# New inputs of a projection written chunk by chunk during the last slot of the product before it

## The diff under test

In the last slot of the old product, after each weight unit q of the new product's first slot, ScalarE waits until TensorE has used unit q of the old product and writes input chunks 4q to 4q+3; VectorE writes their low parts after its own weight unit q. The old product's last block is taken from PSUM between VectorE's units 2 and 3, where before it was taken after four or eight of the input chunks. After `out0` and `out1` ScalarE also waits for the residual additions that make xT, the last two chunks for the last one. The numbers of casts, subtractions and matmuls are unchanged.

```diff
@@ -1344,17 +1344,25 @@
                     up(cnt, "hi")
                     if beside:
                         beside(n + q)
-            def gemm(stage, then=None, lead=False, block=None, more={}, beside=None, unrolled=0):
+            def gemm(stage, then=None, lead=False, block=None, more={}, beside=None, unrolled=0, turn=None):
 
                 kper, rounds = kper_of(stage), GEMM[stage][1]
                 if lead:
                     high_parts(stage, 0, kper)
+                def last_slot(s):
+
+                    def after_unit(n):
+                        if beside and n < 4 * first:
+                            beside(n)
+                        if turn:
+                            turn(n - 4 * s)
+                    high_parts(then, 0, kper_of(then), after_unit, 4 * s)
                 first = unrolled * NS
                 for s in range(first):
                     if s + 1 < rounds * NS:
                         high_parts(stage, s + 1, kper, beside, 4 * s)
                     elif then:
-                        high_parts(then, 0, kper_of(then), beside, 4 * s)
+                        last_slot(s)
                     if block:
                         block(0, s)
                 left = rounds - unrolled
@@ -1367,6 +1375,8 @@
                 for s in range(first, first + NS if left else first):
                     if s < first + NS - 1:
                         high_parts(stage, NS * (left - 1) + s + 1, kper)
+                    elif then and turn:
+                        last_slot(s)
                     elif then:
                         high_parts(then, 0, kper_of(then))
                     if block:
@@ -1375,6 +1385,25 @@
             def gained(src, n, k, c0, c1):
                 for c in range(c0, c1):
                     nc.scalar.activation(xH[:, c, 0:n], src[:, c, 0:n], ACT.Copy, scale=gcol(k)[:, c:c + 1]).then_inc(s_x_hi, 1)
+            def unit_used(stage, q):
+
+                act.wait_ge(s_unit_done, 4 * (GEMM[stage][2] - 1) + q + 1)
+            def gained_after(stage, k):
+
+                def turn(q):
+                    unit_used(stage, q)
+                    gained(xT, T, k, 4 * q, 4 * q + 4)
+                return turn
+            def gained_behind(stage, k):
+
+                def turn(q):
+                    unit_used(stage, q)
+                    act.wait_ge(s_acc_free, BLOCKS[stage] - NS * GEMM[stage][1] + min(2 * q + 2, NS * GEMM[stage][1] - 1))
+                    gained(xT, T, k, 4 * q, 4 * q + 4 if q < 3 else KC - 2)
+                    if q == 3:
+                        act.wait_ge(s_acc_free, BLOCKS[stage])
+                        gained(xT, T, k, KC - 2, KC)
+                return turn
 
             def rows_read(stage):
 
@@ -1415,11 +1444,9 @@
                         root(rstd, T)
                     if l == 0 and n == 6:
                         root(rstdm, MEM)
-                gemm(f"mem{l}", then="kv" if l else "ua", beside=norms, unrolled=1)
-                act.wait_ge(s_unit_done, 4 * GEMM[f"mem{l}"][2])
                 if l:
                     act.wait_ge(s_acc_free, BLOCKS["down01"])
-                gained(xT, T, GKV if l else GMIX[0], 0, KC)
+                gemm(f"mem{l}", then="kv" if l else "ua", beside=norms, unrolled=1, turn=gained_after(f"mem{l}", GKV if l else GMIX[0]))
             def memory_rows(l):
 
                 def turned(n):
@@ -1487,11 +1514,6 @@
                 turn(16)
                 sample_exps(128, 2 * NC4)
             def ffn(l):
-                act.wait_ge(s_unit_done, 4 * GEMM[f"out{l}"][2])
-                act.wait_ge(s_acc_free, BLOCKS[f"out{l}"] - 1)
-                gained(xT, T, GFFN[l], 0, KC - 2)
-                act.wait_ge(s_acc_free, BLOCKS[f"out{l}"])
-                gained(xT, T, GFFN[l], KC - 2, KC)
                 def norms(n):
                     if n == 2:
                         root(rstd, T)
@@ -1516,12 +1538,10 @@
             sample_memory()
             rows_read("cmem0")
             mixed_high("out0")
-            gemm("out0", then="up00")
+            gemm("out0", then="up00", turn=gained_behind("out0", GFFN[0]))
             ffn(0)
             memory(1)
-            gemm("kv", then="ub", beside=memory_rows(1), unrolled=1)
-            act.wait_ge(s_unit_done, 4 * GEMM["kv"][2])
-            gained(xT, T, GMIX[1], 0, KC)
+            gemm("kv", then="ub", beside=memory_rows(1), unrolled=1, turn=gained_after("kv", GMIX[1]))
 
             act.wait_ge(s_gate_sum, up(cnt, "gate_sum"))
             nc.scalar.activation(gate[:, :], gate[:, :], ACT.Exp, scale=-1.0).then_inc(s_exps, 1)
@@ -1604,7 +1624,7 @@
                     nc.scalar.activation(SX[0:DB, 0:NC12], SX[0:DB, 0:NC12], ACT.Exp, scale=SCALE).then_inc(s_sample_exps, 1)
             act.wait_ge(s_value_tile, SIDE_T)
             mixed_high("out1")
-            gemm("out1", then="up10")
+            gemm("out1", then="up10", turn=gained_behind("out1", GFFN[1]))
             ffn(1)
             root(rstd, T)
             for q in range(4):
@@ -1736,42 +1756,58 @@
                 dve.wait_ge(s_sc_ready, up(cnt, "sc_ready"))
                 return (cnt["sc_ready"] - 1) % 2
 
-            def low_parts(stage, s, kper, beside=None, n=0):
+            def low_parts(stage, s, kper, beside=None, n=0, qs=range(4)):
 
                 for q, (raw, hi, lo) in enumerate(slot_units(stage, 0, s, kper)):
+                    if q not in qs:
+                        continue
                     dve.wait_ge(s_hi, up(cnt, "hi"))
                     v.tensor_tensor(lo, raw, hi.bitcast(F32), ALU.subtract).then_inc(s_split, 1)
                     if beside:
                         beside(n + q)
-            def gemm(stage, block, per=1, then=None, lead=False, steps=0, more={}, beside=None, unrolled=0, last=None):
+            def gemm(stage, block, per=1, then=None, lead=False, steps=0, more={}, beside=None, unrolled=0, turn=None):
 
                 kper, (g0, rounds, _) = kper_of(stage), GEMM[stage]
                 if lead:
                     low_parts(stage, 0, kper)
-                def taken(i, s, end=False):
+                def taken(i, s):
                     if s % per == per - 1:
                         dve.wait_ge(s_unit_done, 4 * (i * NS + g0 + s + 1))
-                        if end and last:
-                            last()
                         block(i, s, 2 * ((s // per) % 2))
+                def last_slot(i, s):
+
+                    def after_unit(n):
+                        if beside and n < 4 * first:
+                            beside(n)
+                        if turn:
+                            turn(n - 4 * s)
+                    low_parts(then, 0, kper_of(then), after_unit, 4 * s, range(3))
+                    taken(i, s)
+                    low_parts(then, 0, kper_of(then), after_unit, 4 * s, (3,))
                 first, left = unrolled * NS, rounds - unrolled
                 for s in range(first):
+                    if s + 1 == rounds * NS and turn:
+                        last_slot(0, s)
+                        continue
                     if s + 1 < rounds * NS:
                         low_parts(stage, s + 1, kper, beside, 4 * s)
                     elif then:
                         low_parts(then, 0, kper_of(then), beside, 4 * s)
-                    taken(0, s, s + 1 == rounds * NS)
+                    taken(0, s)
                 if left > 1:
                     with rounds_of(dve, cnt, left - 1, {"hi": 4 * NS, "acc_free": NS // per, "dve_step": steps, **more}) as i:
                         for s in range(first, first + NS):
                             low_parts(stage, s + 1, kper)
                             taken(i, s)
                 for s in range(first, first + NS if left else first):
+                    if s == first + NS - 1 and turn:
+                        last_slot(left - 1, s)
+                        continue
                     if s < first + NS - 1:
                         low_parts(stage, s + 1, kper)
                     elif then:
                         low_parts(then, 0, kper_of(then))
-                    taken(left - 1, s, s == first + NS - 1)
+                    taken(left - 1, s)
 
             def rms(dst, n):
                 b = sc_take()
@@ -1791,6 +1827,8 @@
                     dve.wait_ge(s_x_hi, up(cnt, "x_hi"))
                     v.scalar_tensor_tensor(xL[:, c, 0:n], src[:, c, 0:n], gcol(k)[:, c:c + 1], xH[:, c, 0:n].bitcast(F32),
                                            ALU.mult, ALU.subtract).then_inc(s_h_ready, 1)
+            def low_of_x(k):
+                return lambda q: split_x(xT, T, k, 4 * q, 4 * q + 4)
             def mixed_low(stage):
                 dve.drain().then_inc(s_mixed, 1)
                 def group(q):
@@ -1821,8 +1859,7 @@
                     v.tensor_tensor(m[:, 2 * (s % 2):2 * (s % 2) + 2, :], acc[:, b:b + 2, 0:MEM], bc(rstdm[:, 0:MEM], 1, 2), ALU.mult).then_inc(s_acc_free, 1)
```

(15 more changed lines are left out.)

## The computation

```python
mem_kv_p = jnp.stack([mem_kv_proj(mem_prompt, g_mem[l], w_mem_kv[l]) for l in range(DEPTH)])
...
h = rmsnorm(x, g_mix[l])
u = h @ w_in_a[l]            # layer 0; layer 1: w_in_b, and shared_kv: rmsnorm(x, g_kv) @ w_kv
...                          # pooling or attention gives z, memory attention gives mo
x = x + jnp.concatenate([z, mo], -1) @ w_out[l]
x = x + swiglu(rmsnorm(x, g_ffn[l]), w_gu[l], w_down[l])
```

## Baseline

| | |
|---|---|
| median of 3 executions | 3586.99 us (3562.49 to 3618.56) |
| the profiled execution, time and span | 3598.23 us, 3596.4 us |
| mean granted TensorE clock | 0.941 |
| TensorE matmul busy | 3429.7 us (95%) |
| VectorE busy | 1960.7 us (55%) |
| ScalarE busy | 1255.0 us (35%) |
| chain that ended last | PE 88%, DVE 5%, issue 2%, ACT 2% |

### Its profile

How to read it: one execution, slowest core, us unless ns; L and a number is a source line. 1 busy time by engine, 2 the same in 40 slices (tenths; PEclk the granted TensorE clock), 3 DMA queues, 4 the chain that set the end, 5 groups by cost and what they waited for, 6 DMA issues and landing times.

```text
span 3596.4 us, 61909 instructions
## 1 busy us (share of the span) xinstructions
PE 3429.7 (95%) x25611; PEld 3292.8 (92%) x25611; DVE 1960.7 (55%) x2599; ACT 1255.0 (35%) x1831; POOL 535.9 (15%) x574
## 2 busy tenths in 40 slices
PE   5999999999999999899999999999999999999997
PEld 5989999999999899888888888888889999999996
DVE  5634687746775646524232232433245877557864
ACT  4422433334333534224333332111123433333332
POOL 0000000000000000201255562366530000000000
PEclk8987999999999999869999997799789999999998
DMA  6534677667766555502655555566556666567753
GB/s 202 181 117 141 187 209 189 181 222 210 190 187 208 180 176 173 181 34 62 159 146 152 155 167 146 140 173 172 148 149 182 171 178 181 175 188 180 187 161 97
DMA packets 635123, 596.63 MB, mean 166 GB/s; under 512 B 20446, under 2 KB 579498, under 8 KB 634295
## 3 DMA queue, kind: packets, MB, share of 16 engines
q1 hardware_dynamic: 590239, 432.87, 42.3%
q0 software_dynamic: 44720, 161.43, 15.5%
HBM read 586.59 MB, written 25.08 MB: 170 GB/s over the span
## 4 chain that ended last, share of the span: by engine, by line
PE 88%; DVE 5%; issue 2%; ACT 2%; DMA 1%; PEld 1%; another core or an unknown queue 1%; SPq 0%; PEldq 0%; POOL 0%; DVEq 0%; ACTq 0%; POOLq 0%
PE acc L713 20%; PE acc L714 19%; PE acc L715 19%; PE acc L1094 4%; PE sc L1133 4%; PE acc L1150 4%; PE acc L1096 3%; PE acc L1095 3%; PE tp L1086 3%; PE acc L1115 2%; PE sc L1052 1%; PE sc L1058 1%; DVE wL L1743 1%; DVE kTL L2134 1%
## 5 line engine op out<-in xcount | busy, mean ns | idle before, releaser
L713 PE MATMUL acc<-xH,wH 128*128 128x264 f32 (+1 forms) x4480 | 1283.3, 286 | 39.9 <-DVE xL L1792 30.9
L714 PE MATMUL acc<-xL,wH 128*128 128x264 f32 (+1 forms) x4480 | 1276.5, 285 | 0.0
L715 PE MATMUL acc<-xH,wL 128*128 128x264 f32 (+1 forms) x4480 | 1275.5, 285 | 0.0
L1743 DVE TENSOR_TENSOR wL<-wraw,wH 128x1024 fp32r<-128x1024 f32 (+2 forms) x816 | 910.0, 1128 | 656.9 <-ACT wH L1343 651.0
L1343 ACT CAST wH<-wraw 128x1024 fp32r<-128x1024 f32 (+2 forms) x816 | 785.1, 964 | 1202.8 <-PE acc L715 1119.4
L713 PEld LDWEIGHTS acc<-xH,wH 128*128 128x128 f32 x4480 | 850.4, 190 | 42.5 <-issue 42.1
L714 PEld LDWEIGHTS acc<-xL,wH 128*128 128x128 f32 x4480 | 851.1, 190 | 0.2
L715 PEld LDWEIGHTS acc<-xH,wL 128*128 128x128 f32 x4480 | 848.7, 189 | 0.0
L2134 DVE TENSOR_TENSOR kTL<-tp,kTH 128x512 fp32r<-128x512 f32 x256 | 176.8, 692 | 602.3 <-ACT kTH L1557 494.9
L713 PE MATMUL acc<-hidH,wH 128*128 128x264 f32 x1408 | 400.9, 285 | 8.5 <-DVE wL L1743 8.5
L715 PE MATMUL acc<-hidH,wL 128*128 128x264 f32 x1408 | 400.4, 284 | 0.0
(11 more groups left out here) (339 smaller groups left out, 3581.1 us busy)
## 6 DMA issues: line engine op xcount, KB each, us to landing
wraw<-in_w_gu SPq DMA_DIRECT2D x176, 1024.0 KB, 8.8
wraw<-in_w_down SPq DMA_DIRECT2D x64, 768.0 KB, 6.4
wraw<-in_w_down SPq DMA_DIRECT2D x64, 640.0 KB, 5.6
wraw<-in_w_out SPq DMA_DIRECT2D x32, 1024.0 KB, 8.1
wraw<-in_w_kv SPq DMA_DIRECT2D x24, 1024.0 KB, 6.9
wraw<-in_w_mem_kv SPq DMA_DIRECT2D x16, 1024.0 KB, 6.6
wraw<-in_w_in_a SPq DMA_DIRECT2D x16, 1024.0 KB, 7.3
ring<-in_cache_mem_kv SPq DMA_DIRECT2D x32, 512.0 KB, 11.4
```

The source lines that it names most:

```text
L713: mmul(o, wh[:, k, m, :], high(kk), start=first, stop=False)
L714: mmul(o, wh[:, k, m, :], low(kk), start=False, stop=False)
L715: mm = mmul(o, wl[:, k, m, :], high(kk), start=False, stop=last)
L1743: v.tensor_tensor(lo, raw, hi.bitcast(F32), ALU.subtract).then_inc(s_split, 1)
```

## A guess before measuring

The prediction took the kernel as bound by TensorE almost throughout. Four changes of input, each 4.1 us idle plus 1.7 us of clock, sum to 23 us, from 3587 to 3564 us, range 3540 to 3592 us.

## On the chip

New time over old: 0.9937, so faster.

With the change the kernel takes 3562.43 us, the median of 19 runs (3547.04 to 3595.05); the kernel before takes 3592.71 us in 19 runs (3562.49 to 3618.56). The ratio is 0.9937, with a 95% interval of 0.9912 to 0.9962: 22.6 us faster (14 to 32 us by the interval). It is not the quotient of the medians, which lie 30.3 us apart; the means lie 23.7 us apart, and all that follows goes by the ratio.

What follows compares the result with a forecast made beforehand.

Steps and rivals of the forecast that it cites:

- Four waits of 4.1 us: At four changes of input, TensorE's idle time before the new product's first matmul would go, 16.4 us together.
- two for the memory inputs: TensorE's waits for the memory inputs, 11.4 us and about 3 us, would not be touched by the change.
- The change from kv to ub: At this fifth change of input, gate matmuls already keep TensorE busy for 5.98 us, so nothing would be gained.
- the 5.98 us of the prediction: Time the gate matmuls were read to keep TensorE busy during the change of input from kv to ub.
- 1.7 us of clock on top: After each of the four waits, lowered clock costs 15 matmuls, some 1.7 us, read from 4 us after mem1's wait.
- no new wait: In the last slot VectorE needs 2.93 us a unit, ScalarE 2.6, TensorE about 2.7; chunks would still come in time.
- the prediction had 2.7: TensorE's time for a unit of 24 matmuls, about 2.7 us, taken from 36 matmuls in 4 us.
- The way to a slower kernel: Saved time returns as lower clock elsewhere while ScalarE and VectorE let weight units come late: about 3600 us; slower, chance 0.02.

## Afterwards

### Why the prediction was right

The kernel before wrote all sixteen input chunks of a new product only after the old product's last unit, so TensorE stood still at each change of input. The change lets ScalarE and VectorE write the chunks as the old units are used up, and TensorE goes on without a stop: its waits for these inputs fell from 30.9 us in six to 14.1 us in two. These 16.8 us, with the clock that each stop had cost, estimated at 7.8 us in all, are the main cause of the gain: 24.0 us over the changed stretches of the trace, 22.6 us in the runs (ratio 0.9937, 0.9912 to 0.9962). The forecast was 23 us.

- Four waits of 4.1 us, 16.4 us, would go, and two for the memory inputs stay. Right: 16.8 us are gone. With only the two changes of input after the out projections made, two waits of 4.1 us were back (23.2 us in four), and only the stretches with the changed places gained, 6.6 and 5.7 us.
- The change from kv to ub would gain nothing, as the gate matmuls cover it. Right: that stretch took 119.3 us before and 119.2 us after. The gate matmuls cover even more than was read: they run for 7.2 us; the 5.98 us of the prediction are what its window, which ended at 1401 us, held of them.
- Each wait costs 1.7 us of clock on top. Right in kind, and in size in part by luck. The 1.7 us came from a window of 4 us at a granted clock of 0.5 after mem1, but there the clock stayed down until 1257.2 us, 6.0 us of TensorE's work. Behind the four waits TensorE worked at the lower clock for 4.7, 3.4, 6.0 and 3.2 us. At 0.220 us from one matmul to the next instead of 0.121, this is an estimated loss of 2.1, 1.5, 2.7 and 1.4 us, 1.9 us on the mean: the prediction cut the longest of the four short and took the rest for its equals. The stretches agree: they gained 6.6, 5.7, 7.1 and 4.5 us, on the mean 1.9 us beyond the 4.1 us of idle time. Singly they agree less well, because a spell of lowered clock elsewhere in a stretch adds to it (the one early in out0 to up00 was at 0.55 over 80 us with the change, at 0.57 before). With the waits filled by useless matmuls the granted clock stayed at 1.00 where it had been 0.69 to 0.74, and 18 more waits of 3.2 us cost 5.1 us each.
- The Trainium skill, "TensorE: Matmul & The Clock Gate", section Terms, puts the penalty of a stretch at half clock at half of its length. The traces here are a little milder: matmuls start 0.220 us apart at a granted clock of 0.5 and 0.121 us apart at 1.00, a loss of 0.45. The same page of the Trainium skill, section "HAM oscillation — how this bites in real kernels", has a kernel that pays for the falling clock anew at each repeated wait; here it was lowered after 17 of the 18 waits that were added to the kernel before.
- VectorE and ScalarE, now with the old product's last slot to keep up with, would bring no new wait. Right: VectorE takes 2.93 us for a unit and its chunks, TensorE 2.8 to 2.9 us for a unit (the prediction had 2.7, from a row that counts matmuls reaching into its window), the last chunks were ready at 110.1 us, 4 us before TensorE came to them, and TensorE's waits for weights were 9.6 us in all against 10.2 us. If only the first four chunks are written early, waits of 1.3 to 2.4 us come up at the second unit; so the later chunks do have to be early as well, though they count for less.
- The way to a slower kernel, a chip that takes the gain back as a lower clock elsewhere, did not happen: the mean granted clock was 0.944 over 19 runs with the change and 0.942 over 19 of the kernel before. In the profiled execution an unchanged stretch of 1170 us did take 11.0 us more at a clock of 0.88 instead of 0.90, but it took 1148 and 1153 us in two kernels that hold the change in part, and runs of one kernel differ in the same way: the kernel after ranges from 3545.3 us at 0.949 to 3593.3 us at 0.935.

### What to carry to other kernels

Where one buffer of inputs serves two products in turn, free it unit by unit: TensorE reads the new product's first chunks first, so these are the ones that have to be written before the old product ends, and the rest can follow at the pace at which it uses them. Price a stop of TensorE at more than its idle time, and count the matmuls behind it until the clock is back up, at several stops and not at one; here 4.1 us idle cost 6.0 us, and 3.2 us cost 5.1 us, both on the mean. When the run-to-run spread is larger than the effect, measure the stretches between instructions that both kernels share, and look at the granted clock in each before its difference is put down to the change.

### What the runs showed of the hardware

- The granted clock fell also around idle gaps shorter than the 4.1 us at issue. After 1.3 us it stayed at 1.00 (two gaps), after 2.4 us it was 0.57 on the mean of the next 4 us (two gaps), and around gaps of 3.2 us it was lowered in 17 cases of 18. In the eighteenth, at 906 us, it was not. The length of a gap is thus not all that decides.
- What a gap of one length cost in clock varied: behind four gaps of 4.1 us TensorE worked at the lower clock for 3.2 to 6.0 us.
- Matmuls whose results no one needs hold the clock: ten float32 matmuls of constants in each of four gaps did it, and the loads of 254 GB/s right behind them did not change it.
- The spread between runs of one kernel is mostly clock: over 19 runs the spans went from 3545 to 3593 us, span times mean granted clock only from 3354 to 3369 us.
